# Rebuilding the opening and the ending of a two-layer decoder trunk: packed norm weights, a first weight piece in halves, rounding on ScalarE, output in token rows

## The diff under test

- The norm weights lie in the same array as the tokens, ahead of them, and come with the first of four transfers, all issued by ScalarE; SyncE loads the first weight piece in two halves, and each half is split by itself.
- TensorE runs three matmuls on zeros first. Before a sub-layer's first piece it waits for single chunks of x, not for pairs. In the first sub-layer the sum of squares comes before the fourth piece, not the third.
- x times the norm weight and the rounding are one ScalarE instruction per chunk (`scale=gain`); `xl` is one VectorE instruction per chunk; `xg` goes.
- Layers are unrolled in the program; before, layer 0 was the body of a loop of one turn.
- In the last piece the first of two output chunks is finished first. The statistic of a token is made on its own partition (two columns), `h` times the weight is transposed by TensorE, and VectorE and ScalarE scale while they evict; the output is in token rows.

```diff
+GAINS = (3 * DEPTH + 1) * DC
+HALF = PIECE // 2
+WARM = 3
+OUT_TOK = [N_META, N_META + P]
...
-        h = sb("h", [P, DC, T])
+        gain_h = sb("gain_h", [P, GAINS + DC * T])
+        gain = gain_h[:, 0:GAINS].rearrange("p (n c) -> p n c", c=DC)
+        h = gain_h[:, GAINS:].rearrange("p (c t) -> p c t", t=T)
...
+        hg = rg[:, :, 0:SEQ]
+        out_tok = rv[:, 0:2, :]
...
-            with eng.Fori(0, DEPTH - 1) as l:
+            for l in range(DEPTH):
                 layer(l)
-            layer(DEPTH - 1)
... sync
-            load(0, 0)
-            load_h(1)
+            sp_.dma_start(raw[:, 0, 0:HALF], stream[0, :, 0:HALF]).then_inc(raw_first, 16)
+            sp_.dma_start(raw[:, 0, HALF:], stream[0, :, HALF:]).then_inc(raw_ready[0], 16)
             load(1, 1)
-            load_h(3)
...
+            sp_.wait_ge(out_ready, 1)
+            sp_.dma_start(h_out[0:P, 0:4 * P], out_tok[:, 0, 0:4 * P]).then_inc(out_stored, 16)
+            sp_.wait_ge(out_ready, 2)
+            sp_.dma_start(h_out[P:2 * P, 0:4 * P], out_tok[:, 1, 0:4 * P]).then_inc(out_stored, 16)
... scalar, hi_of_h
-                eng.activation(xh[:, c:c + 2, q0:T], xg[:, p % 2, :, q0:T], ACT.Copy).then_inc(xh_ready, 1)
+                for c in (2 * p, 2 * p + 1):
+                    eng.activation(xh[:, c, q0:T], h[:, c, q0:T], ACT.Copy, scale=gain[:, rnd, c:c + 1]).then_inc(xh_ready, 1)
... scalar, start
+            for p in range(PAIRS):
+                c0, c1 = (GAINS + 2 * p * T if p else 0), GAINS + 2 * (p + 1) * T
+                eng.dma_start(gain_h[:, c0:c1], h_in[:, c0:c1]).then_inc(h_loaded[p], 16)
             eng.preload_act_table_set("sqrt_and_others")
+            eng.wait_ge(raw_first, 16)
+            eng.activation(w_hi[:, 0, 0:HALF], raw[:, 0, 0:HALF], ACT.Copy).then_inc(hi_first, 1)
+            eng.wait_ge(h_loaded[0], 16)
+            hi_of_h(0, 0, 0)
+            eng.wait_ge(raw_ready[0], 16)
+            eng.activation(w_hi[:, 0, HALF:], raw[:, 0, HALF:], ACT.Copy).then_inc(hi_ready, 1)
+            eng.wait_ge(h_loaded[1], 16)
+            hi_of_h(0, 1, 0)
+            split_hi(1, 1, first=True)
+            eng.wait_ge(h_loaded[2], 16)
+            hi_of_h(0, 2, 0)
+            squares_of_h(0, 0, 0)
+            eng.wait_ge(h_loaded[3], 16)
+            hi_of_h(0, 3, 0)
+            squares_of_h(0, 1, 0)
+            split_hi(2, 2, first=True)
+            squares_of_h(0, 2, 0)
+            split_hi(3, 3, first=True)
+            squares_of_h(0, 3, 0)
... scalar, end
-            rms(3 * DEPTH, N_META)
+            eng.activation(r[:, 0:2], ms[:, 0:2], ACT.Sqrt).then_inc(tok_rms, 1)
+            for i in range(2):
+                eng.wait_ge(tok_r, 1)
+                eng.wait_ge(turned, 2 * i + 2)
+                eng.activation(out_tok[:, i, 4 * P:], bank[:, 2 * i + 1, :], ACT.Copy, scale=ms[:, i:i + 1]).then_inc(out_halves, 1)
+                eng.wait_ge(out_halves, i + 1)
+                eng.dma_start(h_out[i * P:(i + 1) * P, 4 * P:], out_tok[:, i, 4 * P:]).then_inc(out_stored, 16)
... vector
+            def lo_of_chunk(rnd, c, q0, done):
+                eng.wait_ge(xh_ready, rnd * DC + (c + 1))
+                eng.scalar_tensor_tensor(xl[:, c, q0:T], h[:, c, q0:T], gain[:, rnd, c:c + 1], xh[:, c, q0:T].bitcast(F32),
+                                         ALU.mult, ALU.subtract).then_inc(done, 1)
             def lo_of_h(rnd, p, q0):
+                lo_of_chunk(rnd, 2 * p, q0, x_half)
+                lo_of_chunk(rnd, 2 * p + 1, q0, x_ready)
... vector, end
-            norm_factor(3 * DEPTH, N_META)
-            for p in range(PAIRS - 1):
-                eng.tensor_tensor(h[:, 2 * p:2 * p + 2, N_META:T], h[:, 2 * p:2 * p + 2, N_META:T], twice(r, N_META),
-                                  ALU.mult).then_inc(out_ready, 1)
+            eng.tensor_scalar(ms[:, 0:2], bank[:, 4, 0:2], 1.0 / DC, EPS, ALU.mult, ALU.add).then_inc(tok_ms, 1)
+            eng.wait_ge(tok_rms, 1)
+            eng.reciprocal(ms[:, 0:2], r[:, 0:2]).then_inc(tok_r, 1)
+            for i in range(2):
+                eng.tensor_scalar(out_tok[:, i, 0:4 * P], bank[:, 2 * i, :], ms[:, i:i + 1], None, ALU.mult).then_inc(out_ready, 1)
... tensor
+            for i in range(WARM):
+                pe.matmul(bank[:, 7, 0:T], gv[:, 0, 0:P], gv[:, 0, :], start=True, stop=True)
...
-                up(base + 2, 0, {2 if f else 0: lambda: sum_of_squares(l * 3 + 2 * f, q0)})
-                up(base + 3, 1)
+                first = l == f == 0
+                up(base + 2, 0, None if first else {2 if f else 0: stats})
+                up(base + 3, 1, {0: stats} if first else None)
...
+            def turn_rows(i, half):
+                pe.wait_ge(gained, 4 * half + 4)
+                for c in range(4 * half, 4 * half + 4):
+                    mm = pe.transpose(bank[:, 2 * i + half, P * (c % 4):P * (c % 4) + P], hg[:, c, P * i:P * i + P], ident)
+                mm.then_inc(turned, 1)
... tensor, end
-            sum_of_squares(3 * DEPTH, N_META, True)
+            turn_rows(0, 0)
+            for i, t in enumerate(OUT_TOK):
+                pe.matmul(bank[:, 4, i:i + 1], ssq[:, 0, t:t + P], ones[:, 0:1], start=(i == 0), stop=False, skip_group_check=True)
+            for i, t in enumerate(OUT_TOK):
+                mm = pe.matmul(bank[:, 4, i:i + 1], sqh[:, 1, t:t + P], ones[:, 0:1], start=False, stop=True, skip_group_check=True)
+            turn_rows(0, 1)
+            turn_rows(1, 0)
+            turn_rows(1, 1)
```

More of the change, by code:

```diff
@@ L77, with trunk @@
 SQUARES = 5 * P
-def trunk(nc, stream, h_in, gains, gn_gains, tables, squares, h_out):
+def trunk(nc, stream, h_in, gn_gains, tables, squares, h_out):
     with ExitStack() as ctx:
@@ L110, in trunk @@
         vsum = sb("vsum", [P, 3, 2])
-        gain = sb("gain", [P, 3 * DEPTH + 1, DC])
         gn_gain = sb("gn_gain", [P, DEPTH, HEADS])
@@ L153, in first_query @@
         def first_query(l):
-            return N_META if isinstance(l, int) and l == DEPTH - 1 else 0
+            return N_META if l == DEPTH - 1 else 0
         def rotary(k, qf):
@@ L163, in evicted, with layers @@
             return l * UNITS + (u - U_V + 1)
-        def layers(eng, layer):
-            with eng.Fori(0, DEPTH - 1) as l:
+        def layers(layer):
+            for l in range(DEPTH):
                 layer(l)
-            layer(DEPTH - 1)
         raw_ready = [sem(f"raw_ready{i}") for i in range(RING)]
         hi_ready, lo_ready, piece_done = sem("hi_ready"), sem("lo_ready"), sem("piece_done")
-        gains_in, gn_gains_in, table_in, squares_in = sem("gains_in"), sem("gn_gains_in"), sem("table_in"), sem("squares_in")
+        gn_gains_in, table_in, squares_in = sem("gn_gains_in"), sem("table_in"), sem("squares_in")
+        raw_first, hi_first, lo_first, x_half = sem("raw_first"), sem("hi_first"), sem("lo_first"), sem("x_half")
         h_loaded = [sem(f"h_loaded{p}") for p in range(PAIRS)]
         pads_ready, masks_ready, out_stored = sem("pads_ready"), sem("masks_ready"), sem("out_stored")
-        scaled_out, out_ready, last_out = sem("scaled_out"), sem("out_ready"), sem("last_out")
-        h_new, x_scaled, xh_ready, x_ready = sem("h_new"), sem("x_scaled"), sem("xh_ready"), sem("x_ready")
+        gained, last_half, last_sq, last_sum, sums_done = (sem("gained"), sem("last_half"), sem("last_sq"),
+                                                           sem("last_sum"), sem("sums_done"))
+        turned, tok_ms, tok_rms, tok_r, out_ready = (sem("turned"), sem("tok_ms"), sem("tok_rms"), sem("tok_r"),
+                                                     sem("out_ready"))
+        out_halves = sem("out_halves")
+        h_new, xh_ready, x_ready = sem("h_new"), sem("xh_ready"), sem("x_ready")
         sq_ready, ssq_added, ssum_done = sem("sq_ready"), sem("ssq_added"), sem("ssum_done")
@@ L206, in load @@
                 sp_.dma_start(raw[:, j, :], stream[n]).then_inc(raw_ready[j], 16)
-            def load_h(p):
-                sp_.dma_start(h[:, 2 * p:2 * p + 2, :], h_in[:, 2 * p:2 * p + 2, :]).then_inc(h_loaded[p], 16)
-            load(0, 0)
-            load_h(1)
+            sp_.dma_start(raw[:, 0, 0:HALF], stream[0, :, 0:HALF]).then_inc(raw_first, 16)
+            sp_.dma_start(raw[:, 0, HALF:], stream[0, :, HALF:]).then_inc(raw_ready[0], 16)
             load(1, 1)
-            load_h(3)
             load(2, 2)
@@ L230, in _ @@
                     load(j, i * RING + j)
[L231 to L237, removed]
+            sp_.wait_ge(out_ready, 1)
+            sp_.dma_start(h_out[0:P, 0:4 * P], out_tok[:, 0, 0:4 * P]).then_inc(out_stored, 16)
+            sp_.wait_ge(out_ready, 2)
+            sp_.dma_start(h_out[P:2 * P, 0:4 * P], out_tok[:, 1, 0:4 * P]).then_inc(out_stored, 16)
+            sp_.wait_ge(out_stored, 16 * 4)
         @block.gpsimd
@@ L256, in _ @@
                 add_squares(3 * DEPTH, p)
[L258 to L261, removed]
         @block.scalar
@@ L276, in hi_of_h @@
```

(166 more changed lines are left out.)

## What the kernel has to compute

```python
def rmsnorm(x, g):
    r = lax.rsqrt(jnp.mean(x * x, axis=-1, keepdims=True) + EPS)
    return (x * r) * g

def swiglu(x, w_gu, w_down):
    a, b = jnp.split(x @ w_gu, 2, axis=-1)
    return (jax.nn.silu(a) * b) @ w_down

for l in range(DEPTH):          # DEPTH = 2, D_FF = 2816
    h = h + 0.5 * swiglu(rmsnorm(h, ffn1_norm[l]), ffn1_w_gu[l], ffn1_w_down[l])
    h = h + mixer(rmsnorm(h, mix_norm[l]), w_in[l], ...)   # retention and stick-breaking attention
    h = h + 0.5 * swiglu(rmsnorm(h, ffn2_norm[l]), ffn2_w_gu[l], ffn2_w_down[l])
return rmsnorm(h, final_norm)[:, CHUNK:]
```

## The kernel as it stood

| | |
|---|---|
| time, median of 3 runs | 1347.0 us (1346.66 to 1347.02) |
| span of the profiled execution | 1345.0 us |
| PE busy | 1321.6 us (98%) |
| DVE busy | 845.6 us (63%) |
| ACT busy | 640.3 us (48%) |
| POOL busy | 36.2 us (3%) |
| DMA | 219.53 MB, mean 163 GB/s |

### Profiler output for the unedited kernel

How to read it: one execution, slowest core, us unless ns; L and a number is a source line. 1 busy time by engine, 2 the same in 40 slices (tenths; PEclk the granted TensorE clock), 3 DMA queues, 4 the chain that set the end, 5 groups by cost and what they waited for, 6 DMA issues and landing times.

```text
span 1345.0 us, 26386 instructions
## 1 busy us (share of the span) xinstructions
PE 1321.6 (98%) x10440; PEld 1295.3 (96%) x10440; DVE 845.6 (63%) x980; ACT 640.3 (48%) x812; POOL 36.2 (3%) x27
## 2 busy tenths in 40 slices
PE   6999999999999999999999999999999999999996
PEld 6999999999999999999999999999999999999996
DVE  6666557756654776665576665577556557766654
ACT  5444445444545544444444444464545455544441
POOL 1000001000000010000010000010000000100000
PEclk9999999999999999999999999999999999999998
DMA  7655555553334556556556555556543345566651
GB/s 271 193 173 175 180 176 152 178 171 116 106 110 112 169 153 193 175 174 181 174 157 187 173 175 175 180 152 179 171 126 103 117 129 177 184 186 187 185 190 61
DMA packets 61205, 219.53 MB, mean 163 GB/s; under 512 B 6992, under 2 KB 8272, under 8 KB 61008
## 3 DMA queue, kind: packets, MB, share of 16 engines
q1 hardware_dynamic: 60704, 217.93, 53.4%
q10 hardware_dynamic: 432, 0.59, 0.1%
HBM read 217.44 MB, written 1.05 MB: 162 GB/s over the span
## 4 chain that ended last, share of the span: by engine, by line
PE 92%; DVE 4%; issue 2%; ACT 1%; DMA 0%; POOL 0%; DVEq 0%; ACTq 0%; POOLq 0%
PE bank L706 29%; PE bank L707 28%; PE bank L708 28%; PE bank L908 1%; PE bank L894 1%; PE bank L922 1%; PE bank L873 1%; DVE w_lo L437 1%; PE bank L802 1%; ACT act L346 1%; PE bank L785 1%; DVE act L533 0%; DVE r L459 0%; DMA gain<-gains 0%; DVE xg L445 0%
## 5 line engine op out<-in xcount | busy, mean ns | idle before, releaser
L437 DVE TENSOR_TENSOR w_lo<-raw,w_hi 128x1024 fp32r<-128x1024 f32 x408 | 507.7, 1249 | 308.2 <-ACT w_hi L274 304.2
L706 PE MATMUL bank<-xh,w_hi 128*128 128x272 f32 (+1 forms) x2240 | 646.6, 289 | 11.7 <-DVE xl L451 11.2
L274 ACT ACTIVATE w_hi<-raw 128x1024 fp32r<-128x1024 f32 x408 | 427.9, 1056 | 457.5 <-PE bank L708 454.2
L707 PE MATMUL bank<-xl,w_hi 128*128 128x272 f32 (+1 forms) x2240 | 642.7, 287 | 0.0
L708 PE MATMUL bank<-xh,w_lo 128*128 128x272 f32 (+1 forms) x2240 | 640.5, 286 | 0.0
L706 PEld LDWEIGHTS bank<-xh,w_hi 128*128 128x128 f32 x2240 | 423.3, 189 | 14.1 <-DVE xl L451 10.5
L707 PEld LDWEIGHTS bank<-xl,w_hi 128*128 128x128 f32 x2240 | 421.9, 188 | 0.2
L708 PEld LDWEIGHTS bank<-xh,w_lo 128*128 128x128 f32 x2240 | 422.0, 188 | 0.0
L706 PE MATMUL bank<-gh,w_hi 128*128 128x272 f32 (+1 forms) x1024 | 293.1, 286 | 0.0
L707 PE MATMUL bank<-gl,w_hi 128*128 128x272 f32 (+1 forms) x1024 | 292.1, 285 | 0.0
L708 PE MATMUL bank<-gh,w_lo 128*128 128x272 f32 (+1 forms) x1024 | 291.9, 285 | 0.0
(11 more groups left out here) (104 smaller groups left out, 622.3 us busy)
## 6 DMA issues: line engine op xcount, KB each, us to landing
raw<-stream SPq DMA_DIRECT2D x408, 512.0 KB, 3.7
table<-tables SPq DMA_DIRECT2D x1, 2000.0 KB, 9.2
out<-h SPq DMA_DIRECT2D x4, 256.0 KB, 2.7
h<-tokens ACTq DMA_DIRECT2D x2, 272.0 KB, 5.9
h<-tokens SPq DMA_DIRECT2D x2, 272.0 KB, 6.0
dec<-squares SPq DMA_DIRECT2D x1, 192.0 KB, 8.0
square<-squares SPq DMA_DIRECT2D x1, 128.0 KB, 7.9
gain<-gains ACTq DMA_DIRECT2D x1, 28.0 KB, 5.3
```

What stands on the lines that cost most here:

```text
L274: eng.activation(w_hi[:, slot, :], raw[:, slot, :], ACT.Copy).then_inc(hi_ready, 1)
L437: eng.tensor_tensor(w_lo[:, slot, :], raw[:, slot, :], w_hi[:, slot, :].bitcast(F32), ALU.subtract).then_inc(lo_ready, 1)
L706: pe.matmul(out, wh, hi, start=first, stop=False)
L707: pe.matmul(out, wh, lo, start=False, stop=False)
```

## A guess before measuring

TensorE, busy for 98% of the span, was taken to set the time, with little but its idle ends to win. Opening 3.8 us plus ending 2.7 us made 6.5 us, so 1340.5 us, range 1337.0 to 1343.5.

## On the chip

The kernel needs nearly the same time, 0.27% less.

The changed kernel takes 1342.64 us (median of 7, 1342.27 to 1344.63) against 1346.94 us before: ratio 0.9973, 95% interval 0.9963 to 0.9984. It is faster by 4.3 us where 6.5 were forecast. Its executions fall into two groups, four at 1342.3 to 1342.6 and three at 1344.0 to 1344.6; the profiled one is of the upper group (1344.63 us, span 1342.8).

The account below looks back on a forecast made before the run.

Parts of the forecast that it names:

- Opening: Before the first matmul: with norm weights in the first token transfer, it starts at 6.3 us instead of 8.99.
- the chain: First sub-layer: 5.2 us from the norm factor's first step to the end of the first rescaled gate.
- this term of the sum: First rescaled gate: ready at 23 to 25 us instead of 27.29, a gain of 2.3 to 4.5, about 3.8 us.
- Ending: After the bulk: two-column statistics and alternating evictions issue the last store at about 1338.5 us, 2.7 us less.
- In between: Norm boundaries: rounding by ScalarE shortens the latency, but TensorE doesn't wait there, so 0 us.
- The rival that the prediction named: Five boundaries: ScalarE splits weights too late, TensorE waits about 2 us at each, about 1350.5 us; chance of slower 0.03.

## Afterwards

### Why the prediction was right in its direction and missed the bulk

**The main cause of the measured 4.3 us.** The new opening gained 2.75 us and the new ending 2.9, and one side effect took back more than half of that: with the norm weights put ahead of `h`, the matmul operands behind it moved by 224 bytes per partition, and matmuls started 0.2 to 1.1 ns further apart in every stage between opening and ending but the mixer of layer 0 (0.03 ns). That is 3.3 us over 9792 matmuls on weights. The kernel before with this move alone took 1350.11 us against 1346.77 (+3.34); the changed kernel with eight columns of padding (the padded kernel), so that the move is 256 bytes, took 1339.35.

**Opening: the chain was right, the gain near the lower end.** The prediction put the first matmul at 6.3 us (measured 6.63), the first step of the norm factor at 17.6 to 19.8 (19.70), and 5.2 us from there to the end of the first rescaled gate, the first product times the norm factor (19.70 to 24.94, 5.24). The gate came 2.35 us earlier, of 2.3 to 4.5 forecast with 3.8 in the middle, so this term of the sum was too large. The fifth weight piece, which waits for that gate, started at 25.07 us instead of 27.82. Its 2.75 us hold 0.4 us more than the gate's, since in the kernel before TensorE was still busy with the fourth piece when the gate was there. The matmuls on zeros that the change puts ahead of the first real one have no part in the gain: without them the fifth piece started at 24.79 us. What the quicker start saves, the changed kernel waits out ahead of the sum of squares (1.25, 0.51 and 0.33 us, none of which it waits without the zeros); the wait for the gate is 2.41 us with and without them.

**Ending: right in the sum, partly by luck.** The prediction had the last store issued at 1338.5 us on the old clock, 6.2 us behind the start of the last weight matmul, and put the gain at 2.7 us. The ending became 2.9 us shorter (12.71 to 9.80 us behind that start), and the reciprocal went from 1.75 to 0.17 us. But the last store was issued 7.35 us behind that start (9.20 before), a gain of 1.85 us; the rest came from this store landing 2.06 us after its issue instead of 3.12, which was not forecast. The 1.2 us by which it was issued too late are the clock's. TensorE had waited 1.43 us for a sum on VectorE, the granted clock was 0.50 from 1336.2 to 1339.4 us, and the last twelve transposes took 2.80 us. With the opening's wait filled by matmuls, the same ending kept a granted clock of 1.00, the transposes took 1.51 us, and the last store was issued 6.13 us behind the last weight matmul, as forecast. It took longer to land there (2.94 us), so that this ending was only 0.35 us shorter (9.45 us). The 1.43 us of idle time stood there too; why the clock fell during the ending in one execution and not in the other is not shown. VectorE's wait for GpSimd's addition, 1.47 and 1.48 us, stands in both.

**In between: this step failed.** The prediction said that nothing changes between opening and ending. Three things did.
- The operand addresses, +3.3 us, as above. PE was busy at the full granted clock before and after; only the count tells: 601 matmuls in 70 us of one stage before, 595 after, 601 with the padding.
- The clock, +1.5 us in some executions. In the profiled execution TensorE stood idle for 2.41 us ahead of the fifth piece, and then the granted clock was 0.57 on average from 25 to 29 us, with 19 matmuls in that time. With 18 matmuls put into the wait it stayed at 1.00, with 32, and all six executions lay between 1342.19 and 1342.93 us. The Trainium skill ("TensorE: Matmul & The Clock Gate", on the clock gate in part 1) has 1.2 GHz as the default state, which activity releases. The trace agrees: the fall to the lower level came behind 2.41 us of idle time, and the return while matmuls ran.
- The shorter rounding, -1.5 us. The prediction held that TensorE waits at no norm boundary (where one sub-layer ends and the next one's norm begins). It did, a little. Between the padded kernel, which has the old spacings and showed no fall ahead of its ending in its profiled execution, and the kernel before, the stretch between opening and ending differs by 1.5 us; 0.4 and 0.6 us of it lie at the first transposes of the values in each mixer, where the matmul of the kernel before waited for VectorE (0.4 and 0.5 us), and 0.2 and 0.3 us at two of the boundaries of layer 1. That ScalarE's rounding with the norm weight, which takes work from VectorE there, is the reason fits these places but was not run by itself.

In the profiled execution the stretch from the fifth piece to the last weight matmul thus grew by 3.3 + 1.5 - 1.5, which makes 3.3 of the 3.45 us measured. In an execution without the fall, as the median one is by its time, it is 1.8 us, which leaves 3.9 of the 4.3 us gained. That the time still lies inside the range of 1337.0 to 1343.5 us is luck in part: a loss and a gain that had both been put at nothing met there, and without the 1.5 us of the rounding it would have been about 1344.1. The rival that the prediction named, ScalarE splitting weights too late at each boundary, didn't come about: TensorE's only wait for split weights in the changed kernel is one of 0.5 us in the opening.

The same page of the Trainium skill, under "Wait — 56ns, not 53.3ns?", puts back-to-back matmuls at N / 2.4 GHz and about 2.5 ns once the array is warm. By that figure of the page, 256 columns are an estimate of 109.2 ns. Here, with a weight load for each matmul, it was 117.1 or 118.2 ns with the same columns, weights and clock, by where the operands lie; the measurement decides.

### What to carry to other kernels

Packing two tensors into one tile moves everything that is allocated behind it. Here a move by 256 bytes instead of 224 kept the old spacing. Compare matmul counts in a long busy window before and after, since neither busy time nor waits show a slower spacing. An engine that starts earlier into a fixed wait gains nothing: without the matmuls on zeros the fifth weight piece started no later. A reorder that leaves TensorE idle ahead of a chain can cost clock as well as the wait: here the sum of squares was put behind three pieces instead of two, one piece was left to cover a chain of 5.2 us, and the granted clock fell behind the 2.41 us of idle time in some executions. Look at that chain first.

### What the runs showed of the hardware

- A displacement of 224 bytes in a partition, for the operands of fp32r matmuls and the tiles behind them, cost 3.3 us in 1347 (0.25%); one of 256 bytes kept the old spacing. With 224 bytes the spacing grew by 0.3 to 0.6 ns in the feed-forward stages with 272 columns and by 1.1 ns in the last gate and up stage (256 columns), but by only 0.2 ns in the last down stage and 0.03 ns in the mixer of layer 0. What multiple is needed, and which of the moved tiles matters, was not tried.
- The granted clock fell behind an idle time of 2.41 us in two profiled executions, of the changed kernel and of the one without matmuls on zeros, and not in that of the padded kernel with the same wait. In the second of the two TensorE had not paused between its first matmul and this wait. By their times 13 of 23 executions had such a fall, at about 1.5 us each, and none of six with the wait filled.
- Three matmuls on zeros ahead of the first real one were followed by 19 and 20 matmuls up to 9 us in two profiled executions, and by only eleven in a third (the padded kernel), as many as without them.
